# Cross-attention regrouped: query weights times keys, and values times output weights, formed once per layer

## The diff under test

Once per layer (in the instance with p = 0) the kernel now multiplies the query weights with the keys (unit kind "ms": head by head, 1024 x 256 each, scaled by 1/16) and the values with the output weights (unit kind "xv"). Both are evicted from PSUM as bf16 into a staging tile (OUTU), stored to internal DRAM tensors, and loaded in both instances of the layer through the ring like any other weight. The scores come directly from the normalised tokens and "ms", the residual directly from the transposed softmax weights and "xv"; queries and heads of the prompt aren't made. The values are now made with channels on partitions, as the keys were. The sample group keeps its queries and its output projection ("q" where p = 0, "xw" where p = 1), now as separate groups of matmuls.

```diff
+    ms_d = nc.dram_tensor("ms", [NL, 4, 128, 2048], BF16, kind="Internal").ap()
+    xv_d = nc.dram_tensor("xv", [NL, 4, 128, 2048], BF16, kind="Internal").ap()
...
+            if 1 <= o <= 4:
+                add("qt", o - 1)
...
-    for k in ("mx", "q", "x"):
+    for k in ("mx", "xw", "ms", "q", "xv") if p == 0 else ("mx", "ms", "xw", "xv"):
         for i in range(4):
             add(k, i)
... (TensorE, in the merge loop, p = 0)
+                        if 1 <= o <= 4:
+                            hd = o - 1
+                            qw = wt("qt", hd)
+                            w.wait_ge(*E.at(V, "kvc", hd))
+                            for i in range(4):
+                                ps = single((q, "mq", hd, i), (A, "mq", hd, i))
+                                for b in range(2):
+                                    d0 = (2 * i + b) * 128
+                                    for kc in range(2):
+                                        ins = pe.matmul(ps[:, b * 256:(b + 1) * 256], qw[:, kc * 1024 + d0:kc * 1024 + d0 + 128], KT[:, 2 * hd + kc, :], start=(kc == 0), stop=(kc == 1))
+                                ins.then_inc(*E.up(P, "mq", hd, i))
+                            free("qt", hd)
... (TensorE, after the mixer's output projection)
+                if p == 0:
+                    w.wait_ge(*E.at(V, "kvc", 7))
+                    for i in range(4):
+                        xw = wt("xw", i)
+                        for j in range(4):
+                            ps = single((q, "xp", i, j), (V if j % 2 else A, "xp", i, j))
+                            for a in range(4):
+                                hm = (j % 2) * 4 + a
+                                for fc in range(2):
+                                    c = 2 * (hm // 2) + fc
+                                    ins = pe.matmul(ps[:, a * 128:(a + 1) * 128], VF[:, c, (hm % 2) * 128:(hm % 2 + 1) * 128], tile(xw, (j // 2) * 8 + c), start=(fc == 0), stop=(fc == 1))
+                            ins.then_inc(*E.up(P, "xp", i, j))
+                        free("xw", i)
+                        if i == 1:
+                            ones_half(P, A, A, q, 2, 1)
+                            ones_sample(P, A, q, 2)
                 def scores(t):
                     ps = pair((q, "sc", t), (A, "ex", t))
-                    w.wait_ge(*E.at(A, "q", t // 4, 7))
-                    if p == 0:
-                        w.wait_ge(*E.at(V, "kvc", 7))
-                    for h in range(4):
-                        for dc in range(2):
-                            j = 2 * h + dc
-                            ins = pe.matmul(ps[:, h // 2, (h % 2) * 256:(h % 2 + 1) * 256], QB[:, j, t * 128:(t + 1) * 128], KT[:, j, :], start=(dc == 0), stop=(dc == 1))
+                    for hp in range(2):
+                        for kc in range(8):
+                            w.wait_ge(*E.at(V, "h", 2, t // 4, kc))
+                            ins = pe.matmul(ps[:, hp, :], HB[:, kc, t * 128:(t + 1) * 128], wt("ms", 2 * hp + kc // 4)[:, (kc % 4) * 512:(kc % 4 + 1) * 512], start=(kc == 0), stop=(kc == 7))
                     ins.then_inc(*E.up(P, "sc", t))
...
-                w.wait_ge(*E.at(V, "h", 2, 0, 7))
-                for j in range(8):
-                    proj1("q", 0, j, HB, (A, "q", 0, j))
...
+                scores(0)
+                if p == 1:
+                    ones_half(P, A, A, q, 2, 1)
+                for t in range(1, 8):
+                    scores(t)
+                    if t > 2:
+                        turn(t - 3)
+                    if t == 4:
                         if p == 0:
+                            w.wait_ge(*E.at(V, "hS", 2))
+                            sample8("q", hsm, "qS", (A, "qS"))
+                            for u in range(4):
+                                free("q", u)
+                        else:
+                            w.wait_ge(*E.at(A, "oS"))
+                            sample8("xw", lambda kc: QS[:, kc * 64:(kc + 1) * 64], "xS", (V, "xS"))
+                            for u in range(4):
+                                free("xw", u)
                 for u in range(4):
-                    free("q", u)
-                values(0)
-                scores(5)
-
+                    free("ms", u)
+
+                w.wait_ge(*E.at(A, "pt", 3))
                 for o in range(8):
-                    proj1("x", 0, o, MB, (V, "x", 0, o), ready=lambda kc: (A, "o", 0, kc))
...
+                    proj1("xv", 0, o, PT, (V, "x", 0, o))
+                    if o in (0, 1, 3):
+                        turn(5 + (0, 1, 3).index(o))
+                w.wait_ge(*E.at(A, "pt", 7))
                 for o in range(8):
-                    proj1("x", 1, o, MB, (V, "x", 1, o), (lambda kc: QS[:, kc * 64:(kc + 1) * 64]) if p == 1 else None, (V, "xS"), lambda kc: (A, "o", 1, kc))
+                    proj1("xv", 1, o, PT, (V, "x", 1, o))
... (GpSimd's queue, loads of the ring)
+                elif name[1] == "ms":
+                    for b in range(2):
+                        w.wait_ge(*E.at(f"d_ms{b}", 2 * lq, 2 + b))
+                    src = ms_d[lq, name[2]]
+                elif name[1] == "xv":
+                    for b in range(2):
+                        w.wait_ge(*E.at(f"d_xv{b}", 2 * lq, 2 + b))
+                    src = xv_d[lq, name[2]]
... (VectorE, p = 0, ahead of norm(2, 1); ScalarE takes j = 0 and 2 in the same way)
+                    for i in range(4):
+                        w.wait_ge(*(E.at(f"d_xv{i % 2}", q, i - 2) if i > 1 else E.at(f"d_ms{i % 2}", q, i + 2)))
+                        for j in (1, 3):
+                            w.wait_ge(*E.at(P, "xp", i, j))
+                            dve.tensor_copy(OUTU[i % 2][:, j * 512:(j + 1) * 512], bank("xp", i, j)).then_inc(*E.up(V, "xp", i, j))
```

More of the change, by code:

```diff
@@ L43, in layer_units @@
         out += [("g", o, 0), ("y", o), ("g", o, 1), ("kv", o)]
-    out += [("mx", i) for i in range(4)] + [("q", i) for i in range(4)] + [("x", i) for i in range(4)]
+    out += [("mx", i) for i in range(4)] + [("q", i) for i in range(4)] + [("xw", i) for i in range(4)] + [("qt", i) for i in range(4)]
     out += [("up", i) for i in range(22)] + [("dn", i) for i in range(11)]
@@ L176, in emit_program @@
     o_mk = dout("o_mk", [NL, 128, 8, 256])
-    o_mv = dout("o_mv", [NL, 128, 2, 1024])
+    o_mv = dout("o_mv", [NL, 128, 8, 256])
     o_as = dout("o_as", [NL, 128, 4, NS, 34])
@@ L204, in emit_program @@
         VN = MR[:, 16384:20480].rearrange("p (b n) -> p b n", b=8)
-        QB = MR[:, 0:8192].rearrange("p (c n) -> p c n", c=8)
         PT = MR[:, 8192:16384].rearrange("p (c n) -> p c n", c=8)
@@ L217, in emit_program @@
         KT = KVU.bitcast(BF16)[:, 0:2048].rearrange("p (c m) -> p c m", c=8)
-        VT = KVU.bitcast(BF16)[:, 2048:4096].rearrange("p (c f) -> p c f", c=2)
+        VF = KVU.bitcast(BF16)[:, 2048:4096].rearrange("p (c m) -> p c m", c=8)
+        OUTU = [WU.bitcast(BF16)[:, 12 * WB + i * 2048:12 * WB + (i + 1) * 2048] for i in range(2)]
         USX = KVU[:, :].rearrange("p (c s r) -> p c s r", c=4, s=NS)
@@ L621, in tensor_program @@
                         for b in range(2):
[L622 to L625, removed]
+                            ins = group(ps[:, b * 256:(b + 1) * 256], lambda kc: tile(kw, b * 8 + kc), lambda kc: MEMB[:, kc, :], 8)
                         ins.then_inc(*E.up(P, "kv", o))
                         free("kv", o)
+                        if 1 <= o <= 4:
[10 more added lines that the diff above has]
+                            free("qt", hd)
                     elif o < 2:
@@ L699, in turn @@
                     ins.then_inc(*E.up(P, "pt", t))
-                def values(h):
-                    w.wait_ge(*E.at(A, "pt", 4 * h + 3))
-                    for j in range(8):
-                        ps = single((q, "av", h, j), (A, "o", h, j))
-                        ins = group(ps, lambda mc: VT[:, mc, j * 128:(j + 1) * 128], lambda mc: PT[:, 2 * (j // 2) + mc, hs(h)], 2)
-                        ins.then_inc(*E.up(P, "av", h, j))
-                w.wait_ge(*E.at(V, "h", 2, 0, 7))
-                for j in range(8):
-                    proj1("q", 0, j, HB, (A, "q", 0, j))
-                    if j == 2:
-                        ones_half(P, A, A, q, 2, 1)
-                        if p == 0:
-                            ones_sample(P, A, q, 2)
@@ L740, in tensor_program @@
-                values(1)
-                if p == 1:
-                    w.wait_ge(*E.at(A, "oS"))
+                    proj1("xv", 0, o, PT, (V, "x", 0, o))
+                    if o in (0, 1, 3):
+                        turn(5 + (0, 1, 3).index(o))
+                w.wait_ge(*E.at(A, "pt", 7))
                 for o in range(8):
-                    proj1("x", 1, o, MB, (V, "x", 1, o), (lambda kc: QS[:, kc * 64:(kc + 1) * 64]) if p == 1 else None, (V, "xS"), lambda kc: (A, "o", 1, kc))
+                    proj1("xv", 1, o, PT, (V, "x", 1, o))
```

(112 more changed lines are left out.)

3 lines of the change are left out of this document (removed).

## What the kernel has to compute

```python
mk = (mem_prompt @ w_mk[l]).reshape(nb, N_MEM, X_HEADS, X_HEAD_DIM)      # 256 x 4 x 256
mv = (mem_prompt @ w_mv[l]).reshape(nb, N_MEM, X_HEADS, X_HEAD_DIM)
...
q = (rmsnorm(x, g_xattn) @ w_q).reshape(n, t, X_HEADS, X_HEAD_DIM)
s = jnp.einsum('nthd,nmhd->nhtm', q, mem_k.astype(q.dtype), preferred_element_type=jnp.float32)
p = jax.nn.softmax(s * (X_HEAD_DIM ** -0.5), axis=-1)
o = jnp.einsum('nhtm,nmhd->nthd', p.astype(x.dtype), mem_v.astype(x.dtype)).reshape(n, t, D_MODEL)
x = x + o @ w_xo
```

## Where the time went without the edit

| what | value |
|---|---|
| median of 3 runs | 2934.18 us (2933.41 to 2982.24) |
| the profiled execution, its own time | 2933.3 us |
| its span on the slowest core | 2931.8 us (cores: 2922.0 to 2931.8) |
| mean granted TensorE clock of the cores | 0.983 to 0.986 |
| PE busy | 2750.5 us, 94% of the span, 17052 matmuls |
| DVE, ACT, POOL busy | 53%, 36%, 22% |
| chain that ended last | PE 75%, DVE 10%, issue 4%, POOL 4%, ACT 3% |
| DMA | 321.97 MB, mean 110 GB/s |

### Its profile

One profiled execution on the slowest core, in us unless ns is written; L12 is line 12 of the kernel. 1 busy time (PEld: TensorE's weight loads), 2 busy tenths in 40 slices (PEclk: granted clock), 3 DMA queues, 4 the chain that ended last, 5 costly groups with the idle time before them and its releaser, 6 DMA issues.

```text
span 2931.8 us, 44343 instructions; the slowest of 8 cores (2922.0 to 2931.8 us)
## 1 busy us (share of the span) xinstructions
PE 2750.5 (94%) x17052; PEld 1322.5 (45%) x17052; DVE 1568.1 (53%) x1713; ACT 1049.9 (36%) x1677; POOL 633.8 (22%) x761
## 2 busy tenths in 40 slices
PE   7899998999999998999999999889997999989996
PEld 3445544444444444444444455434443444444443
DVE  3854444674364444787257444557535544447952
ACT  3432235443142126444133222644433321364431
POOL 2220000342111000266013100014401100003651
PEclk9999999999999999999999999999999999999998
DMA  9655543687879543445773655338759574333441
GB/s 211 135 121 101 102 79 51 101 144 173 175 119 170 83 71 62 78 65 111 174 174 66 147 98 97 52 64 143 154 93 221 101 158 74 65 80 59 72 88 61
DMA packets 97245, 321.97 MB, mean 110 GB/s; under 512 B 12624, under 2 KB 15184, under 8 KB 96016
## 3 DMA queue, kind: packets, MB, share of 16 engines
q0 software_dynamic: 62064, 225.73, 46.6%
q1 hardware_dynamic: 34976, 93.41, 10.2%
HBM read 497.07 MB, written 30.49 MB: 180 GB/s over the span
## 4 chain that ended last, share of the span: by engine, by line
PE 75%; DVE 10%; issue 4%; POOL 4%; ACT 3%; SPq 2%; DMA 1%; DVEq 0%; POOLq 0%; ACTq 0%
PE PS L335 46%; PE PS L825 10%; PE PS L657 7%; PE PS L342 3%; DVE WU L1288 2%; DVE WU L1291 2%; ACT WU L1100 2%; POOL MR L1800 1%; PE PS L350 1%; PE PS L640 1%; SPq L1915 1%; PE PS L337 1%; DVE HB L1261 1%; POOL KVU L1816 1%; DVE RX L1288 1%
## 5 line engine op out<-in xcount | busy, mean ns | idle before, releaser
L335 PE MATMUL PS<-HB,RING 128*128 128x512 bf16 x6432 | 1482.6, 382 | 47.8 <-DVE WU L1288 21.8
L335 PEld LDWEIGHTS PS<-HB,RING 128*128 128x128 bf16 x6432 | 526.0, 98 | 630.0 <-issue 72.1
L1699 POOL DMA_DIRECT2D RING<-wall x364 | 199.0, 549 | 1841.2 <-PE PS L337 462.5
L1288 DVE SCALAR_TENSOR_TENSOR WU<-PS,PP,WU 128x1023 f32<-128x1023 f32 x352 | 450.2, 1280 | 115.1 <-ACT HF L1182 95.6
L1291 DVE TENSOR_TENSOR WU<-PS,WU 128x1024 f32<-128x1024 f32 (+1 forms) x144 | 176.3, 1224 | 435.4 <-PE PS L335 229.3
L825 PE MATMUL PS<-MR,RING 128*128 128x512 bf16 x1408 | 314.4, 379 | 3.7 <-POOL MR L1800 3.7
L1063 ACT ACTIVATE WU<-PS 128x1024 f32<-128x1024 f32 x128 | 131.0, 1023 | 512.8 <-PE PS L335 256.7
L1291 DVE TENSOR_TENSOR RX<-RX,PS 128x512 f32<-128x512 f32 (+1 forms) x160 | 122.8, 791 | 344.4 <-PE PS L825 123.5
L1177 ACT ACTIVATE WU<-PS,PP 128x1024 f32<-128x1024 f32 x176 | 210.8, 1201 | 253.0 <-POOL MR L1800 105.7
L337 PE MATMUL PS<-HS,RING 128*128 128x64 bf16 x1472 | 284.9, 194 | 0.0
L335 PE MATMUL PS<-MR,RING 128*128 128x512 bf16 x1024 | 246.9, 379 | 0.0
(11 more groups left out here) (244 smaller groups left out, 2497.0 us busy)
## 6 DMA issues: line engine op xcount, KB each, us to landing
RING<-wall POOLq DMA_DIRECT2D x364, 512.0 KB, 6.7
RX<-WU SPq DMA_DIRECT2D x128, 131.5 KB, 10.1
RING<-ckT POOLq DMA_DIRECT2D x32, 512.0 KB, 8.1
RING<-cvN POOLq DMA_DIRECT2D x32, 512.0 KB, 9.0
RX<-xpT SPq DMA_DIRECT2D x16, 512.0 KB, 16.7
xmid<-RX SPq DMA_DIRECT2D x16, 512.0 KB, 6.6
WU<-xmid SPq DMA_DIRECT2D x16, 512.0 KB, 10.3
RX<-xmid SPq DMA_DIRECT2D x16, 512.0 KB, 16.3
```

What stands on the lines that cost most here:

```text
L335: ins = pe.matmul(ps[:, h, :], lhs(kc), rhs(kc)[:, hs(h)], start=(kc == 0), stop=(kc == nk - 1))
L1288: return dve.scalar_tensor_tensor(out=out, in0=in0, scalar=scalar, in1=in1, op0=op0, op1=op1)
L1699: pool.dma_start(out=RING[s][:, :], in_=src).then_inc(*E.up(f"w{s}", name, by=16))
```

## On the chip

The kernel needs nearly the same time, 0.38% less.

| | kernel before | kernel after |
|---|---|---|
| median of all runs | 2970.36 us (7 runs, lowest 2932.32) | 2922.50 us (7 runs, lowest 2917.98) |
| ratio of the times | 1 | 0.9962, 95% interval 0.9947 to 0.9976 |
| profiled execution, span of the slowest core | 2931.8 us | 2921.0 us |
| spans of the eight cores | 2922.0 to 2931.8 us | 2904.0 to 2921.0 us |
| PE busy | 2750.5 us | 2728.3 us |

In some executions, whatever the kernel, the cores of one die run at a lower clock and the time is longer; the ratios leave these out, and the other executions of the kernel before took 2932 to 2934 us. The change makes the kernel faster by 0.4%, some 11 us, where 22 us (2912 us) were forecast with a range of 2886 to 2938 us.

What follows compares the result with a forecast made beforehand. TensorE, busy 94% of the span, was taken as the bound. 2934 - 25 (work) - 24 (softmax waits) + 30 (reloads) gave about 2915 us, set to 2912 for transpose waits possibly hidden; range 2886 to 2938 us, 8 times in 10.

Steps and rivals of the forecast that it cites:

- The work: TensorE matmuls: 62 us of old scores and products with the values removed, 17 and 20 us of new products added, net 25 us less.
- The old softmax waits: Around transposes and score banks, about 8 us per instance; most should go, 20 to 28 us over four instances, 24 in the sum.
- Around the stretches: Query weights times keys, added once per layer: 64 matmuls of 256 columns each time, 17 us in all.
- The reload of "xv" behind the last scores: New wait on ring slots freed only after the last scores: 7 to 8 us stall per instance, about 30 us in all.
- The stores: Stores of the two products to DRAM: said to lie behind other work of TensorE, with nothing added to the sum.
- its way to the slower side: Loads landing together stall TensorE 15 us and more per instance, products' eviction and store 10 us per layer; time about 2960 us.

## Review

### Why the prediction was wrong, point by point

- **The work: right in kind, the gain a little larger.** The forecast took 62 us of matmuls as removed (old scores 33.2 us, products with the values 29.1 us) and 37 us as added (17 us for query weights times keys, 20 us for values times output weights). After, the two products show 15.3 and 17.2 us busy, and 15.3 us each where nothing holds them up. With the loads and stores moved out of the way by a new order of units in the ring of eight weight slots ("xv" no longer takes the slots of "ms", and is loaded while the scores run), the four attention stretches, each from the mixer's output projection to the FFN's up projection, hold 50 us less TensorE work than before; by the forecast it was 42 (62 less 20, the other product lying outside them).
- **The old softmax waits: taken too large.** The forecast had 8 us of them in each instance and took 24 us in all as gone, because each transpose stands three tiles of scores behind. Before, TensorE waited 24.4 us ahead of the transposes. With that new order of units 19.2 us of that kind are left, 15.9 of them behind ScalarE's copies of the transposes; all idle time in the four stretches fell by 18.5 us (slowest cores). The stretches took 427 us in place of 495.5 us, 68 us less, where the forecast's work and waits make 66: that the two agree is in part luck, as 8 us more of work and 6 us less of waits cancel.
- **Around the stretches: 16 us more, where the forecast had 17 us.** Only 14 to 15 of the 16 us are the product that was meant, query weights times keys in the merge loop; the rest is a sum of +7 and -6 us that nobody forecast.
- **The reload of "xv" behind the last scores: right in kind, too large.** In the changed kernel each "xv" unit takes the ring slot of an "ms" unit, which is free only after the last scores. The forecast had 7 to 8 us of stall per instance for this, 30 us in all. TensorE waits 5.6 to 6.3 us per instance on the slowest core, and the first matmuls behind the wait run at half clock; but the wait also hides about 2 to 3 us of waits on the transposes that come back when it goes. With the new order in the second half of the prompt alone, that is in two of the four instances, each of these got 5 us shorter, so it is some 18 to 20 us in all.
- **The stores: this is the step that failed.** The forecast said "The stores of the products lie behind other work of TensorE" and set nothing for them in the sum. They cost 20 us. Four products are staged in two buffers, so the third and fourth wait for the first two stores; and beside the stores the sample group's query weights are loaded, so that a store of 512 KB landed in 8.5 us in the median and in up to 14.6 us. TensorE idled 12.0 + 4.7 us in the two instances that form the products, and then ran the scores below full clock, 16.3 us for 64 matmuls that take 13.8. With four staging buffers the kernel took 2901.5 us in place of 2922.4 us; with only the query weights' loads held back until the stores had landed, and still two buffers, it took 2898 to 2905 us and a store landed in 3.1 us. The forecast named this loss, 10 us per layer, which is what it came to, but only in its way to the slower side.

The sum by what was measured: -68 us in the attention stretches, +16 us around them, +18 us for the reloads, +20 us for the stores: -14 us; the median core gained 13 us and the slowest 11 us. That the forecast of 22 us missed this by only some 10 us is luck too: the 20 us that it left out for the stores stand against 10 to 12 us that it had too much for the reloads. **The main cause of the small gain is that the regrouping's products go through DRAM twice in TensorE's way: 38 of the 52 us that it saves net (68 less 16) are given back to waits for a store and for a load, and to the lower clock behind them.** With the order of the ring units changed, so that neither wait is left, and the same matmuls, the kernel took 2883.1 us, ratio 0.9826 (0.9808 to 0.9844).

The DMA half of this is a rule of the Trainium skill too ("DMA: Bandwidth & Descriptors", section "Issuing engines are not separate DMA queues"): DMAs of the sync and the gpsimd engine run on the same 16 DMA engines and interleave, whoever started them. The traces agree: the stores were issued on SyncE's queue and the loads on GpSimd's, and the stores took 9.3 us (median, core 5) with the query weights' loads beside them and 3.3 us with these held back. The same page's section "Queues, rings and completion order" says that each DMA engine goes round-robin between its queue rows by the packet; no run here shows the order of packets.

What stays open: the 16 us around the stretches are 7 us in the first merge loop and, by the medians, 14 us between the second and third stretch and 6 us less before the fourth. Two times 7 us are the product of query weights and keys; the other 7 us, and the 6 us less, come with every variant of the changed kernel. Of the 7 us the traces show the place and not the reason: on core 5, between the second and third stretch, the same 1616 matmuls of 512 columns took 385.0 us in place of 378.6 us, and one wait for ScalarE 3.3 us in place of 0.8 us. The 6 us less lie where, before, TensorE waited on cores 1, 3 and 7 up to 14.3 us, in two waits, for copies between two tiles in SBUF and on cores 0 and 5 up to 9.9 us for ScalarE; after, these waits were at most 9.2 and 4.0 us. No run was made on either.

### What to carry to other kernels

A product that is made once and read back like a weight has two transfers of its own: look for the buffer that its eviction needs next, and for the ring slot that its load needs, and ask when each becomes free. In a ring of fixed order a unit needed right behind another one should not take that one's slot; a change of order, with no work removed, was worth 39 us here, 18 to 20 us of them by the earlier loads and the rest because the stores then had no loads beside them. When you count on a store being short, look at what else the DMA engines carry in that moment, the loads that the same piece of work sets free above all.

### What the runs showed of the hardware

- A store of 512 KB from SyncE's queue landed in 2.8 to 4.1 us (medians of four stores, by core) with next to no load beside it, and in 8.1 to 10.3 us beside four loads of GpSimd's queue that convert float32 weights to bf16 (512 KB each as landed), up to 15.3 us; with four stores issued at once beside those loads in 14.0 us.
- Behind a wait TensorE's matmuls are slower: after 6.1 us of idle time for "xv" the first eight of 512 columns took 3.59 us, where eight take 1.73 us at the full clock. The granted clock was 0.79 from 483 to 499 us, between the two levels of 1.2 and 2.4 GHz. The Trainium skill names the same two levels ("TensorE: Matmul & The Clock Gate", section "Part 1: The HAM clock gate (the "warmup" mystery)"); the trace agrees, with 449 ns per matmul behind the wait and 216 ns at full clock.
- Of two neighbouring cores one waited longer for the same load, in all four pairs (0 and 1, 2 and 3, 4 and 5, 6 and 7): in the trace of the changed kernel cores 0, 2, 5 and 6 waited 22.7 to 23.7 us for "xv" in all and their neighbours 1, 3, 4 and 7 17.0 to 17.5 us. The spans follow: 2914.7 to 2921.0 us for the first four, 2904.0 to 2913.9 us for the others, a spread of 17 us where the kernel before had 10 us. Why one core of a pair is later isn't shown.
